# Down-weight sums moved from VectorE to GpSimd, and the store order on the DMA queue merged, in a two-layer encoder on one core

## What was changed

The 24 sums of down weights a layer are issued by GpSimd instead of VectorE, in an order with its own counting; the order of the later weight loads is changed to suit (A12 first, then A21 and A22). On the sync queue, a tile's first store is put together with its others, so that the gate load of the tile after next is issued behind all of them.

```diff
             def store_even(layer, i):
                 j = i // 2
                 tiles = act_tiles(layer, i)
+                sp.wait_ge(act1, NF * layer + i + 1)
+                store(layer, j, "B11", tiles[1])
                 sp.wait_ge(t_1, NPAIR * layer + j + 1)
                 store(layer, j, "T1", tiles[2])
 
             def store_odd(layer, i):
                 j = i // 2
+                sp.wait_ge(act1, NF * layer + i + 1)
+                store(layer, j, "B21", act_y[1])
                 sp.wait_ge(act0, NF * layer + i + 1)
                 store(layer, j, "B22", act_y[0])
                 sp.wait_ge(t_3, NPAIR * layer + j + 1)
...
                 for i in range(3, NF):
                     if i + 1 < NF:
                         load_gu(layer, i + 1, 0)
-                    if i > 2:
-                        store_act1(layer, i - 1)
-                    if i + 1 < NF:
-                        load_gu(layer, i + 1, 1)
                     if (i - 1) % 2 == 0:
                         store_even(layer, i - 1)
                     else:
                         store_odd(layer, i - 1)
+                    if i + 1 < NF:
+                        load_gu(layer, i + 1, 1)
...
-                store_act1(layer, NF - 1)
                 store_odd(layer, NF - 1)
-                later = []
+                later = [("A12", jj) for jj in range(NBLK)]
                 for jj in range(NBLK):
-                    if jj < 3:
-                        later += [("A12", 2 * jj), ("A12", 2 * jj + 1)]
                     later += [("A21", jj), ("A22", jj)]
...
                 for k in range(2, 38):
                     block_lo(layer, k)
-                    if 3 <= k < 27:
-                        down_sum(layer, k - 3)
                     if k > 6 and k % 6 == 1:
                         add_rows(layer, k // 6 - 1)
...
+                for jj in range(NBLK):
+                    part = blk(jj)
+                    pool.wait_ge(w2_lo, N_BLOCK * layer + jj + 1)
+                    pool.wait_ge(wd_in["A21"][jj // 2], 32 * (layer + 1))
+                    nc.gpsimd.tensor_tensor(out=wd["A11"][:, part, :], in0=wd["A11"][:, part, :],
+                                            in1=wd["A21"][:, part, :], op=ALU.subtract).then_inc(s2_sum, 1)
+                    pool.wait_ge(wd_in["A22"][jj // 2], 32 * (layer + 1))
+                    pool.wait_ge(s2_sum, 24 * layer + 2 * jj + 1)
+                    if jj == 2:
+                        for name in D_ACT:
+                            pool.wait_ge(stored[name], 16 * NPAIR * (layer + 1))
+                    nc.gpsimd.tensor_tensor(out=s2_of(jj), in0=wd["A22"][:, part, :], in1=wd["A11"][:, part, :],
+                                            op=ALU.subtract).then_inc(s2_sum, 1)
+                for jj in range(NBLK):
+                    part = blk(jj)
+                    nc.gpsimd.tensor_tensor(out=wd["A21"][:, part, :], in0=wd["A21"][:, part, :],
+                                            in1=wd["A22"][:, part, :], op=ALU.add).then_inc(s2_sum, 1)
+                    pool.wait_ge(w2_lo, N_BLOCK * layer + NBLK + jj + 1)
+                    pool.wait_ge(s2_sum, 24 * layer + 2 * jj + 2)
+                    nc.gpsimd.tensor_tensor(out=wd["A12"][:, part, :], in0=wd["A12"][:, part, :], in1=s2_of(jj),
+                                            op=ALU.subtract).then_inc(s2_sum, 1)
```

More of the change, by code:

```diff
@@ L351, in store @@
                 sp.dma_start(act_d[layer, D_ACT.index(name), :, j, :], tile[:, :]).then_inc(stored[name], 16)
-            def store_act1(layer, i):
-                sp.wait_ge(act1, NF * layer + i + 1)
-                store(layer, i // 2, "B21" if i % 2 else "B11", act_tiles(layer, i)[1])
             def store_even(layer, i):
@@ L416, in load_ffn @@
                 load_gu(layer, 3, 0)
-                store_act1(layer, 0)
+                store_even(layer, 0)
                 load_gu(layer, 3, 1)
-                store_even(layer, 0)
-                store_act1(layer, 1)
                 store_odd(layer, 1)
@@ L1083, in block_hi @@
                 elif q == 3:
-                    act.wait_ge(s2_sum, 24 * layer + 12 + jj + 1)
+                    act.wait_ge(s2_sum, 24 * layer + 12 + 2 * jj + 1)
                     src = wd["A21"][:, blk(k), :]
@@ L1089, in block_hi @@
                 else:
-                    act.wait_ge(s2_sum, 24 * layer + 18 + jj + 1)
+                    act.wait_ge(s2_sum, 24 * layer + 12 + 2 * jj + 2)
                     src = wd["A12"][:, blk(k), :]
@@ L1637, in block_lo @@
                                         a2[:, s, 0:n, 0, :].bitcast(F32), ALU.subtract).then_inc(a2_lo, 1)
[L1639 to L1667, removed]
             def add_rows(layer, q):
```

## The program it belongs to

```python
def swiglu_ffn(h, w_gate_up, w_down):           # D_FF = 2816
    gu = jnp.einsum('btd,df->btf', h, w_gate_up)
    g, u = gu[..., :D_FF], gu[..., D_FF:]
    return jnp.einsum('btf,fd->btd', jax.nn.silu(g) * u, w_down)

def trunk(x, ...):
    for i in range(2):
        h = rms_norm(x, norm_mix[i])
        x = x + (pool_mixer(h, ...) if i % 2 == 0 else attention_mixer(h, ...))
        h = rms_norm(x, norm_ffn[i])
        x = x + swiglu_ffn(h, ffn_w_gate_up[i], ffn_w_down[i])
    return x
```

## The kernel as it stood

| quantity | value |
|---|---|
| median of 3 runs | 1825.92 us (1821.61 to 1826.75) |
| profiled execution: its own time / span | 1825.92 us / 1824.1 us |
| PE (TensorE matmul) busy | 1717.1 us, 94% |
| DVE (VectorE) busy | 1204.5 us, 66% |
| ACT (ScalarE) busy | 757.9 us, 42% |
| POOL (GpSimd) busy | 202.9 us, 11% |
| mean granted TensorE clock | 0.979 of full |
| GpSimd add, 128x512 f32 (L2110), mean | 1488 ns |
| longest wait of TensorE for L1636, down stage, layer 0 / layer 1 | 4.9 us / 4.8 us |

### Its profile

The page is one execution under the profiler, slowest core; times in us unless marked ns, Lnnn a source line. Parts: engine busy times, 40 slices in busy tenths (PEclk is TensorE's granted clock), DMA queues, the critical chain, the costliest instruction groups (busy, mean ns, idle before and its releaser), DMA issues. The chain is left out here.

```text
span 1824.1 us, 20998 instructions
## 1 busy us (share of the span) xinstructions
PE 1717.1 (94%) x7741; PEld 1408.1 (77%) x7741; DVE 1204.5 (66%) x1620; ACT 757.9 (42%) x1149; POOL 202.9 (11%) x155
## 2 busy tenths in 40 slices
PE   6779999999999999899998999699999999989998
PEld 6557888888877888678776787478888888778887
DVE  5886666566547756656778887876566565557744
ACT  6543333333333335434576554343333333333332
POOL 1420000000000003323124212400000000000000
PEclk9889999999999999999999999889999999999999
DMA  4003323233275332143112112023233232483333
GB/s 170 24 21 121 119 93 116 87 102 123 81 265 200 101 98 81 59 134 109 38 54 60 35 47 81 24 93 116 87 103 123 93 114 88 148 296 116 94 98 120
DMA packets 185785, 188.40 MB, mean 103 GB/s; under 512 B 8354, under 2 KB 138452, under 8 KB 185684
## 3 DMA queue, kind: packets, MB, share of 16 engines
q1 hardware_dynamic: 185684, 187.07, 32.2%
HBM read 137.23 MB, written 44.56 MB: 100 GB/s over the span
## 5 line engine op out<-in xcount | busy, mean ns | idle before, releaser
L666 PE MATMUL bank<-h_T,ring 128*128 128x512 f32 x2112 | 509.2, 394 | 20.2 <-DVE h_T L1510 10.7
L666 PEld LDWEIGHTS bank<-h_T,ring 128*128 128x128 f32 x2112 | 399.7, 190 | 108.8 <-issue 10.2
L691 PE MATMUL bank<-a,w 128*128 128x512 f32 x1848 | 425.3, 392 | 11.4 <-DVE a L1636 11.4
L691 PEld LDWEIGHTS bank<-a,w 128*128 128x128 f32 x1848 | 349.1, 189 | 86.1 <-issue 13.4
L666 PE MATMUL bank<-h_B,ring 128*128 128x512 f32 x1584 | 391.4, 396 | 9.6 <-ACT tmp L1039 4.3
L666 PEld LDWEIGHTS bank<-h_B,ring 128*128 128x128 f32 x1584 | 302.6, 192 | 78.9 <-ACT tmp L1039 5.1
L1563 DVE TENSOR_TENSOR ring<-raw,ring 128x512 fp32r<-128x512 f32 (+1 forms) x178 | 147.7, 831 | 48.4 <-ACT ring L1018 48.3
L1018 ACT CAST ring<-raw 128x512 fp32r<-128x512 f32 (+1 forms) x178 | 128.1, 720 | 69.3 <-PE bank L666 53.7
L1092 ACT CAST w<-wd_A 128x1024 fp32r<-128x1024 f32 x72 | 70.6, 981 | 198.2 <-PE bank L691 198.2
L1632 DVE TENSOR_TENSOR w<-wd_A,w 128x1024 fp32r<-128x1024 f32 x72 | 82.6, 1147 | 96.3 <-ACT w L1092 96.3
L2110 POOL TENSOR_TENSOR tmp<-tmp,tmp 128x512 f32<-128x512 f32 x42 | 62.5, 1488 | 749.2 <-ACT tmp L940 746.9
(11 more groups left out here) (168 smaller groups left out, 2092.2 us busy)
## 6 DMA issues: line engine op xcount, KB each, us to landing
raw<-in_ffn_w_gate_up SPq DMA_DIRECT2D x88, 512.0 KB, 3.8
act_d<-tmp SPq DMA_DIRECT2D x154, 256.0 KB, 2.3
raw<-act_d SPq DMA_DIRECT2D x70, 512.0 KB, 3.5
wd_A<-in_ffn_w_down SPq DMA_DIRECT2D x40, 512.0 KB, 7.0
raw<-in_attn_w_qkv SPq DMA_DIRECT2D x24, 512.0 KB, 3.8
raw<-in_attn_w_o SPq DMA_DIRECT2D x16, 512.0 KB, 4.2
tmp<-tmp SPq DMA_DIRECT2D x80, 64.0 KB, 2.0
raw<-act_d SPq DMA_DIRECT2D x14, 256.0 KB, 2.7
```

The costliest lines, as they stand in the source:

```text
L666: ins = pe.matmul(out[:, :], w, m, start=k in (1, 2, 5) and j == 0 and t == 0, stop=k in (2, 3, 4) and j == 3 and t == 2, skip_group_check ...
L691: ins = pe.matmul(banks[m][:, :], w, h, start=q in (0, 1, 3) and first and t == 0, stop=q in (1, 5, 6) and jj == NBLK - 1 and t == 2, skip ...
```

## Measured

Change in run time: +1.0%.

The changed kernel took 1843.42 us (median; 1840.70 to 1848.66) against 1826.34 us for the kernel before: a ratio of 1.0101, 95% interval 1.0069 to 1.0133: slower by 1%, clear of the interval. The profiled execution took 1842.84 us, its span 1840.9 us. VectorE's busy time rose from 1204.5 to 1234.8 us although 48 sums had left it, and GpSimd's from 202.9 to 344.5 us.

The account below looks back on a forecast made before the run. The prediction took TensorE, busy 94% of the span, to set the time where the change acts. It summed 1825.9 - 9.7 (wait removed) + 5.4 (gate load late) = 1821.6 us and predicted 1821 us, range 1812 to 1833.

Parts of the forecast that it names:

- The removed wait: Down stages: TensorE's waits of 4.87 and 4.8 us behind VectorE's first difference of down weights go, about 9.7 us.
- On GpSimd the difference blocks nobody's residuals: Down stages: VectorE's residuals no longer stand behind a difference waiting for A21; the other sums lie in slack, giving nothing.
- GpSimd is ready in time even at half speed: Down stage: first twelve sums, estimated 3 us each, need some 33 us, ahead of TensorE's sixty us for twelve blocks.
- The gate load behind the stores: Gate/up stages: gate load behind an odd tile's four stores stalls TensorE some 0.3 us; nine tiles, two layers, 5.4 us.
- The prediction's warning: Gate/up stages: gate load one microsecond later stalls all eighteen odd tiles by 1.3 us, 23 us in all; kernel 1839 us.

## Looking back

### Why the prediction was wrong

The measured slowdown has two causes. GpSimd's sums hold up VectorE's residuals in the down stages, which cost 19.6 us and was put at nothing, and gate loads land too late in the gate/up stages, which cost 12.0 us and was put at 5.4 us. Together they outweigh the 11.3 us that the removed wait gives back. The forecast was 1821 us in a range of 1812 to 1833 us; the kernel took 1843.42 us instead of 1826.34 us.

**The removed wait: right, and if anything a little undersized.** The prediction took away TensorE's two waits of 4.9 and 4.8 us, 9.7 us in all. With the same sums left on VectorE and only issued two blocks later, so that no residual stands behind the first one while its weights are on their way, the kernel took 1813.19 instead of 1824.49 us: 11.3 us less (9.7 to 15.0 us by the interval). A part that the prediction left out is TensorE's clock: behind the wait of 4.87 us the granted clock was 0.50, then 0.71, and the matmuls of the next 6.5 us cost about 2.4 us more.

**"On GpSimd the difference blocks nobody's residuals", and GpSimd is ready in time even at half speed: this step failed.** The prediction asked whether GpSimd is fast enough, and not what its work does to VectorE, so it put the cost of the moved sums at nothing. Down-stage residuals (VectorE's subtractions that make the low parts) of 1.22 us took 3.43 us beside a GpSimd sum, two to a block, 6.8 us for a block that TensorE does in 5.7 us, so TensorE waited for residuals eleven times, 13.6 us in all. With the sums moved to GpSimd (and their weight loads reordered), the stores left as before, the kernel took 1832.76 us: 8.3 us more than the kernel before, and 19.6 us more than with the same sums on VectorE two blocks later. Not all of the 19.6 us are waits for residuals by the list (13.9 us in that kernel): two more waits of 1.4 us, which the profile puts down to no engine, end 0.1 us after a residual does, and behind the wait of 3.3 us in each layer TensorE's clock was low (granted 0.54 for 2.7 us and 0.85 for the next 3 us in layer 0, 0.50 for 5.7 us in layer 1), which cost about 1.7 and 2.9 us. With GpSimd's sums written to a scratch tile that no product reads it took 1838.63 us: it is GpSimd's work beside VectorE's and not the lateness of a sum. The trace shows how: a residual issued at 560.80 us ended 1.08 us after GpSimd's sum did, and GpSimd's next sum stood still in its turn; four of VectorE's row sums, with one operand in PSUM, kept their 2.47 us together. Why the kernel with the scratch tile took 5.9 us more than the one with the real sums is open.

The Trainium skill has this rule, in "SBUF — State Buffer", section "SBUF: two separate sides": VectorE and GpSimd share a port pair under an exclusive lock, which a VectorE operation with two SBUF inputs and a GpSimd operation that reads SBUF each hold for the whole instruction, so that the other blocks. The trace agrees, with 3.43 us for two SBUF inputs and an unchanged 2.47 us with one in PSUM. "Perfetto Trace Analysis" of the Trainium skill, section "Optimizing Scalar/DVE Operations", says of moving work between the two engines that it "might not help"; here it cost 8.3 us against the kernel before, although the two waits, 9.7 us, went.

**The gate load behind the stores: the mechanism was right, its size was not.** The prediction had the chain (gate load, block sums, cast, copy, product 7) and 0.3 us for each of eighteen odd tiles, 5.4 us. The new store order alone took 1836.46 instead of 1824.49 us: 12.0 us (8 to 18 us by the interval). The mis-sized term is the load's landing: 3.8 us, the median of all 88 loads in the page before, was put in as if it held at every tile. With the new store order alone 17 waits added up to 11.8 us. Twelve of them, 0.16 to 0.40 us each, are what was forecast. At the other five tiles the gate load landed after 5.0 to 5.7 us; these five waits make 8.9 us of the 11.8, and behind the longest, 2.5 us, the matmuls ran at a granted clock of 0.50. The kernel before showed the spread: the up load behind the stores of an odd tile took 4.4 to 5.4 us at the same five tiles, but nothing waited for it. Why these five land late is open. The prediction's warning, one microsecond more at all eighteen odd tiles and 23 us in all, described what happened at five of them.

**The sum.** In place of -9.7 (wait gone) + 5.4 (gate load late), and nothing for VectorE, the runs give -11.3 (wait gone), +19.6 (VectorE held up by GpSimd) and +12.0 (gate load late): +20.3 us from medians, beside 17.1 us measured for the whole change (its ratio, 1.0069 to 1.0133, stands for 13 to 24 us).

### What to carry to other kernels

Before moving work from VectorE to GpSimd, list what VectorE runs meanwhile: where those operations read two SBUF operands, add the two engines' times up instead of overlapping them (float32 sums of 128x1024 here: 1.22 and 2.40 us alone, 3.4 us for a pair), and hold that against the consumer's time for a block. Where an in-order engine waits for a transfer, try first to issue the waiting operation later on the same engine; two blocks were worth 11.3 us here, with a two-line edit. A load moved behind other transfers in one queue is priced place by place, with the landing times of the loads that already left at that point, wherever its chain has no slack: five slow loads of eighteen made 8.9 of 11.8 us here, and a median hides them.

### What was not expected of the hardware

- A wait of TensorE can cost more than its length: after 4.87 us idle the granted clock was 0.50 for the next 2.5 us and 0.71 for the 4 us behind that. With the new store order alone it was 0.50 for the next 2.1 us after 2.51 us idle.
- GpSimd's float32 sum of 128x1024 took 2.40 us with VectorE idle and up to 3.40 us with it at work, so it lost about the time of one residual, 1.0 us, in each turn.
